# Prompt and sample attention in one loop of 16 slots, sample rows on four column tiles

**Trace summary.** The page is one execution under the profiler, slowest core; times in us unless marked ns, Lnnn a source line. Parts: engine busy times, 40 slices in busy tenths (PEclk is TensorE's granted clock), DMA queues, the critical chain, the costliest instruction groups (busy, mean ns, idle before and its releaser), DMA issues.

```text
span 2624.5 us, 34102 instructions
## 1 busy us (share of the span) xinstructions
PE 2349.7 (90%) x13630; PEld 2007.8 (77%) x13630; DVE 1180.7 (45%) x1696; ACT 856.9 (33%) x1314; POOL 132.4 (5%) x149
## 2 busy tenths in 40 slices
PE   7999898879999999899678889898499999999991
PEld 5775533559999998799567667676499999999991
DVE  1335312042322322566568833302265656656574
ACT  0123311032211212433244413101355555555553
POOL 2000000000000000000023310000200000000001
PEclk9999999889999999899878889899599999999995
DMA  4205256066313321122145522113356766777665
GB/s 130 80 1 165 65 173 201 12 237 238 105 55 81 87 67 49 48 80 82 47 138 149 165 91 64 48 49 96 108 197 216 240 218 221 243 228 240 212 227 168
DMA packets 298948, 349.17 MB, mean 133 GB/s; under 512 B 10951, under 2 KB 253911, under 8 KB 298795
## 3 DMA queue, kind: packets, MB, share of 16 engines
q1 hardware_dynamic: 285574, 299.67, 36.5%
q0 software_dynamic: 12768, 47.49, 4.9%
q10 hardware_dynamic: 504, 0.60, 0.1%
HBM read 299.87 MB, written 47.85 MB: 132 GB/s over the span
## 4 chain that ended last, share of the span: by engine, by line
PE 83%; DVE 7%; ACT 3%; DMA 3%; issue 2%; POOL 1%; SPq 0%; POOLq 0%; DVEq 0%; ACTq 0%
PE ps L722 19%; PE ps L931 16%; PE ps L1194 9%; PE ps L1176 8%; PE ps L948 8%; PE ps L1178 6%; PE ps L907 2%; PE ps L862 2%; PE ps L1179 1%; DMA ring<-cs_rows 1%; PE ps L741 1%; PE ps L736 1%; PE ps L1016 1%; PE ps L822 1%; PE ps L811 1%
## 5 line engine op out<-in xcount | busy, mean ns | idle before, releaser
L722 PE MATMUL ps<-xT,ring 128*128 128x288 f32 (+1 forms) x1184 | 296.9, 414 | 12.7 <-issue 6.5
L722 PEld LDWEIGHTS ps<-xT,ring 128*128 128x128 f32 (+1 forms) x1184 | 225.9, 191 | 82.1 <-issue 10.0
L1176 PE MATMUL ps<-xgs,blk_hi 128*128 128x384 f32 x1232 | 245.8, 338 | 2.8 <-DVE xgs L2110 2.8
L1176 PEld LDWEIGHTS ps<-xgs,blk_hi 128*128 128x128 f32 x1232 | 220.8, 189 | 3.5 <-issue 3.0
L2105 DVE TENSOR_TENSOR blk_lo<-arena,blk_hi 128x2048 fp32r<-128x2048 f32 (+1 forms) x98 | 197.6, 2023 | 33.1 <-ACT blk_hi L1509 33.1
L1798 DVE TENSOR_TENSOR fw_l<-ring,fw_h 128x1024 fp32r<-128x1024 f32 (+1 forms) x60 | 79.8, 1332 | 288.7 <-ACT fw_h L1353 288.7
L1353 ACT ACTIVATE fw_h<-ring 128x1024 fp32r<-128x1024 f32 (+1 forms) x60 | 68.8, 1149 | 405.2 <-PE ps L931 333.5
L722 PE MATMUL ps<-arena,ring 128*128 128x288 f32 x768 | 191.7, 414 | 9.0 <-DVE arena L2025 7.3
L1194 PE MATMUL ps<-blk_hi,hs 128*128 128x512 f32 x704 | 193.7, 393 | 0.0
L722 PEld LDWEIGHTS ps<-arena,ring 128*128 128x128 f32 x768 | 148.9, 194 | 51.9 <-DVE arena L2025 8.1
L1178 PEld LDWEIGHTS ps<-xgs,blk_lo 128*128 128x128 f32 x1408 | 182.5, 192 | 0.0
(11 more groups left out here) (447 smaller groups left out, 3647.1 us busy)
## 6 DMA issues: line engine op xcount, KB each, us to landing
arena<-in_moe_w SPq DMA_DIRECT2D x76, 1024.0 KB, 5.5
ring<-in_moe_w SPq DMA_DIRECT2D x50, 1024.0 KB, 5.4
ring<-in_ssd_w_in SPq DMA_DIRECT2D x48, 512.0 KB, 4.6
ring<-in_ffn_w SPq DMA_DIRECT2D x44, 512.0 KB, 5.2
ring<-in_cache_k SPq DMA_DIRECT2D x64, 256.0 KB, 3.0
arena<-in_cache_v SPq DMA_DIRECT2D x64, 256.0 KB, 3.0
arena<-in_moe_w SPq DMA_DIRECT2D x24, 512.0 KB, 4.1
sorted_x<-ring POOLq DMA_DIRECT2D x1, 10752.0 KB, 36.7
```

The source lines that it names most:

```text
L722: last = mmul(ps[0:M, bank + 2 * j + h, 0:HALF], slot[:, k, j * P:j * P + M], X[:, k0 + k, HALF * h:HALF * (h + 1)], start=(k0 + k == 0), ...
L1176: mmul(o[:, 0:2 * CAP], wh[:, k, :], xgs[:, k, :, :].rearrange("p u n -> p (u n)"), start=(k == 0), stop=False)
```

**Timings so far.**

| | us |
|---|---|
| median of 3 runs (2621.8 to 2630.84) | 2624.99 |
| the profiled execution | 2625.98 |
| its span, first to last instruction | 2624.5 |
| PE busy, of the span | 2349.7 |
| DVE, ACT, POOL busy | 1180.7, 856.9, 132.4 |
| bytes read from memory | 299.87 MB |
| mean granted clock of TensorE | 0.935 |

**Computes.**

```python
# prompt: causal softmax attention over the 512 prompt tokens (two blocks of 256)
p = jax.nn.softmax(lo, axis=-1);  out = einsum('bqhk,bkhd->bqhd', p, v_own)
# sample: 1024 past tokens in 8 cache pages of 128, found through page_table
kp = cache_k[page_table].reshape(Bn, past, H, D);  vp = cache_v[page_table].reshape(Bn, past, H, D)
means = mean of each 256-token block of kp;  s = einsum(q, means)
idx = top 3 of the 4 blocks, by s, for each query and head
out = softmax over the chosen blocks and the new tokens, times V
```

**Patch.** Both attentions run in one loop of 16 slots and a tail of 5 (`for s in range(NA + 5)`), on every engine in an order written out by hand.

- A slot does one quad of K pages for the sample side, and for the prompt side two heads (a pair `hp = s % 4`) of one query block `qt = s // 4`. Every fourth slot (6, 10, 14, 18) also finishes a sample round: its transposes, its product with V; its result is turned back two slots later.
- Sample scores: instead of 64 output partitions that four head pairs fill in turn, each head pair has 32 output partitions of its own (`ps[32 * t:32 * t + 32]`), that is one of four column tiles. The product with V is cut in the same way: per page and head pair 128 columns of V instead of 512 for all heads.
- Prompt scores use all 128 partitions of q, with the other head's half zeroed (`qz`, written by POOL), the division of the prompt weights moves from DVE to POOL, and `weighted` alternates between two column tiles of 64.
- Sample scores are copied to SBUF first (`raw_out`), so that the softmax works there and PSUM is free.
- L1's last two units alternate with the token transposes. K quads 0 to 3 load as soon as L1 has left their ring slot, V of round 0 from `lru_end`. V of the last round goes into the K pages' memory, L2's weights into the memory of the other V pages, and the first feed-forward weights can follow at once.

```diff
+            def keys(s, t):
+                f = 4 * s + t
+                if t == 0:
+                    pe.wait_ge(k_in[s % 4], 16 * QUAD * (s // 4 + 1))
+                if f >= 2:
+                    pe.wait_ge(kt_dve if t % 2 else kt_act, f // 2)
+                for pg in range(QUAD):
+                    last = tr(ps[:, 7 if t % 2 else 4, pg * P:(pg + 1) * P], k_pages[s % 4][:, pg, t * P:(t + 1) * P], ident[:])
...
+                for hh in range(2):
+                    mmul(ps[:, hh, 0:w], qz[:, s % 4, hh, :], proj[:, 4 + hp, 0:w], start=True, stop=False)
+                    last = mmul(ps[:, hh, w - P:w], ident[:], qk_mask[:], start=False, stop=True)
...
+                        last = mmul(ps[r:r + 64, 3, 0:P], v_tok[:, c, hp * P + r:hp * P + r + 64], ppt[:, hh, c * P:(c + 1) * P],
+                                    start=(c == 0), stop=(c == qt))
...
+                    last = mmul(ps[32 * t:32 * t + 32, 5 + half, :], qa[t][:, pr, b2, :], kt[n % 2][:, t, :], start=(b2 == 0), stop=(b2 == 1))
...
+                            last = mmul(ps[32 * t:32 * t + 32, 3, b2 * P:(b2 + 1) * P], p_sT[:, c, 32 * t:32 * t + 32], v,
+                                        start=(c == 0), stop=(c == NPAGES))
...
+            for s in range(NA + 5):
+                now, before_ = s < NA, 1 <= s < NA + 1
+                pr = soft_pr(s)
+                if now:
+                    keys(s, 0)
+                    keys(s, 1)
+                    scores(s)
+                if back_pr(s) is not None:
+                    back(back_pr(s))
+                if pr is not None:
+                    turn_s(pr, 0)
+                if now:
+                    keys(s, 2)
+                    keys(s, 3)
+                if pr is not None:
+                    turn_s(pr, 1)
+                if 2 <= s < NA + 2:
+                    weighted(s - 2)
+                if pr is not None:
+                    turn_s(pr, 2)
+                if before_:
+                    turn(s - 1, 0)
+                if now:
+                    quad_scores(s)
+                    if s % 4 == 3:
+                        own_scores(s // 4)
+                if before_:
+                    turn(s - 1, 1)
+                if pr is not None:
+                    weighted_s(pr)
...
+            for n in range(NA):
+                k_load(n)
+                if n in (0, 10, 14, 15):
+                    for j in range(4):
+                        v_load((0, 10, 14, 15).index(n), j)
```

More of the change, by code:

```diff
@@ L424, in _ @@
             sp.wait_ge(in_pages, 16)
[L425 to L439, removed]
@@ L783, in _, with tokens @@
             pe.wait_ge(gi_ok, LT)
[L784 to L795, removed]
+            def tokens(n):
+                b = TOK_BANK[n]
                 for c, (m, c0) in enumerate(CHUNKS):
@@ L798, in _, with copied @@
                 last.then_inc(kvt_tr, 1)
+            def copied(n):
+                pe.wait_ge(free["l1"], n + 3)
+                pe.wait_ge(free_act1, n + 3)
+            for n in range(L1_GATES, 8):
+                unit("l1", n, L1_BANK[n], [part(C_L1 + n)], xT)
+            copied(6)
+            tokens(0)
+            tokens(1)
+            for n in (8, 9):
+                copied(n - 1)
+                unit("l1", n, L1_BANK[n], [part(C_L1 + n)], xT)
+                for u in (2 * n - 14, 2 * n - 13):
+                    pe.wait_ge(kvt_up, u - 1)
+                    pe.wait_ge(kvt_up_a, u - 1)
+                    tokens(u)
@@ L799, in _ @@
+            copied(9)
+            tokens(6)
+            tokens(7)
             pe.wait_ge(kvt_up, 8)
             pe.wait_ge(kvt_up_a, 8)
[L803 to L812, removed]
@@ L826, in _ @@
[L826 to L838, removed]
@@ new lines, in own_scores @@
+            def own_scores(pr):
+                pe.wait_ge(out_up, OUTS["own", pr])
+                for b2 in range(2):
+                    for t in range(AT):
+                        mmul(ps[32 * t:32 * t + 32, 3, 0:NS], qa[t][:, pr, b2, :], proj[:, 4 + t, SEQ:T], start=(b2 == 0), stop=False)
+                for t in range(AT):
+                    last = mmul(ps[32 * t:32 * t + 32, 3, 0:NS], expand[:, pr, 32 * t:32 * t + 32], seq_maskT[:], start=False, stop=True)
+                last.then_inc(out_mm, 1)
@@ L1343, in _, with keys_out @@
-            act.wait_ge(kv_out, 64)
+                f(dst[0:NS, NCH, (n % 4) * P:(n % 4 + 1) * P], ps[0:NS, TOK_BANK[n] + 1, 0:P], ACT.Copy).then_inc(kvt_up_a, 1)
+            l1(6)
+            act.wait_ge(dve_step.sem, dve_step["lru_end"])
+            for n in range(7, 10):
+                l1(n)
+                tokens(2 * n - 14)
+                tokens(2 * n - 13)
+            tokens(6)
+            tokens(7)
+            def keys_out(s, t):
+                if t == 0 and s >= 2:
+                    act.wait_ge(qs_mm, s - 1)
+                act.wait_ge(kt_mm, 4 * s + t + 1)
+                f(kt[s % 2][:, t, :], ps[:, 4, :], ACT.Copy).then_inc(kt_act, 1)
```

533 lines of the change are left out of this document (318 added, 215 removed).

**After the run.** Faster: a run takes 5.0% less time than it did.

The changed kernel takes 2492.57 us (median of 4 runs, 2490.26 to 2493.87) against 2623.65 of the kernel before on the same chip: ratio 0.9495, 95% interval 0.9475 to 0.9514. Forecast were 2497 us and a range from 2467 to 2545. The profiled execution took 2493.13 us with a span of 2491.3, and L2's first matmul starts at 353.33 us, 133.5 earlier than before. From there to the end of the span both kernels take the same: 2491.3 - 353.33 = 2138.0 and 2624.5 - 486.79 = 2137.7. The whole gain lies ahead of L2.

What follows compares the result with a forecast made beforehand. PE, using half its array and waiting behind each round, was taken as the bound. Start 206, slots 131 and tail 21 put L2 at 358 us against 486.8, 129 less: 2497 us, range 2467 to 2545.

Steps and rivals of the forecast that it cites:

- Four tiles: Sample scores and V product: four column tiles run side by side, a quarter of today's price; V taken at 4.5 us.
- The second bound: A round's product with V: at 0.030 us for each record and weight load, 288 records would take 8.7 us.
- the paid-in-full row of two tiles: Line 1042 of layer 1: 20 records on two alternating column tiles in 1.21 us, 1.9 fold, taken as full gain.
- PE as the bound: In the 16 slots PE needs 116 us, more than any other engine; with waits and clock the slots take 131.
- the rival of the engines' turns: In the slots the other engines' turns set the pace, not PE: 2535 us in all; chance 0.15.
- The sums of the others: Busy time of the other engines in slots and rounds: DVE 78 us, ACT 68, POOL 33, all under PE's 116.
- The clock in the slots: A loss of 5 us charged to the slots, as prompt attention lost at a granted clock of 0.94.
- The tail: After slot 15 the last round runs alone from ranking to turning back: 21 us, against 31.2 today.
- Costed at nothing: Slot start, page and L2 loads, and feed-forward copies behind L2 are hidden; uncovered, start and copies cost 5 us each.
- nothing changes: Behind L2, after the moved feed-forward copies, the stretches take the same time as before.

Runs made afterwards that it cites:

- the repeat: The changed kernel run once more, unaltered, beside later runs on the same chip: 2491.39 us, ratio 0.9488.
- Serial V: Changed kernel with the product of sample weights with V doing all nine matmuls of one column tile before the next tile: 2525.46 us, ratio 0.9614.
- serial quads: Changed kernel with each quad's 512-column score products cut into four of 128, sent one after the other to the same column tile: 2502.08 us, ratio 0.9543.
- the split: Changed kernel with PE, ACT and DVE doing the 16 prompt slots first and the 16 sample slots after them: 2541.29 us, ratio 0.9682.

**Why the prediction was right.**

The mechanism and nearly every term came out; the sum was 358 us for L2 and 353.33 was measured. The terms missed in both directions: the slots began 1.6 us earlier than charged and took 6.5 less, the tail took 3.4 more. That they cancel in part is luck; the range would have held either alone.

- **Four tiles.** Quads 1.00 us (priced 0.895), V 4.07 (priced 4.5, bounds 4.0 to 8.7). The second bound, 0.030 us for each of 288 records and loads, did not apply. Taking the end of the range that the paid-in-full row of two tiles pointed to was right, though no row showed four. The Trainium skill, "TensorE: Matmul & The Clock Gate", section "Measured speedup vs the span model", lists 3.07 fold for four row tiles and 2.38 for three column tiles. That section has no row for four column tiles; this trace shows 3.6 and 3.9 fold for four of 32, more than either.
- **PE as the bound.** Work of PE put back arrives at L2 almost whole (36.4 of 36.4, 21.3 of 22), so the rival of the engines' turns is out as the pace. It is there as a residue: PE stands for 14.4 us of the slots (124.5 less 110.1), where 10.5 were charged, and DVE's work put back arrived too (7.9 for 7.5), most of it by way of PE's clock. The sums of the others came out at or under the price, up to L2: DVE 77.1 us (78), ACT 61.9 (68), POOL 31.8 (33). That DVE was busy for less than half of the prompt attention is a misreading: 40.99 of 79.7 is 51%; no sum used it.
- **The clock in the slots.** 5 us were charged; the granted clock was 1.00, so none were lost in this execution (the repeat fell to 0.96 up to the first product with V). This and the longer waits nearly cancel; the slots took 124.5 against 131 since PE's busy time was 110.1, not 116. About 3 us of the difference were counted twice: the last transposes of prompt weights and the last two products with V run in the tail (330.89 to 335.8), but stand in both sums.
- **The tail** is the step that was mis-sized: 21 forecast, 24.4 measured. I had the chain's pieces and 1 us for the clock, but not that the last ranking stands on DVE behind `turned(15)`, whose weights POOL divides first (2.04 us from 330.04), nor how far the clock would fall (0.79). The runs give both: the place of the ranking with the three banks 3.3 to 3.7 us, the clock 3.1.
- **Costed at nothing.** The loads are hidden with and without own buffers. The feed-forward copies that moved behind L2 cost nothing: the layer norm's stretch takes 30.9 us and took 31.0 before (553.6 to 584.6).
- **Behind L2**, "nothing changes" holds in the sum only. L2 is 2.9 us shorter (63.9 against 66.8), since it now starts at the upper clock (before, the granted clock was 0.50 in its first 3.2 us), and the rest is 3.2 longer; from L2 to the end the two executions of the changed kernel differ by 2.2.

What part has the gain? Serial V costs 36.4 us, serial quads 21.3, and both still overlap some tiles; the split costs 52.1. The sum of the three, 109.8, is under 133.5, and the parts need not add up; the rest (the token transposes among L1's units, the zeroed halves of q, the scores copied to SBUF) wasn't taken apart.

**What to carry to other kernels.**

Where a matmul leaves output partitions unused, and neighbours can go to other column tiles, alternate them product by product; here nearly the whole factor of four came (3.6 and 3.9). In a serial tail, ask of each engine's written order what stands ahead of the late step and who waits for what it passes: moving the ranking ahead of everything gained nothing, even with three banks; between two copies, with three banks, the tail was 3.3 to 3.7 us shorter. And read small changes at the first instruction behind the changed part, not at the end: stretches that nobody touched moved by 13 us.

**What the runs showed of the hardware.**

- Products for other column tiles start while those of an earlier line on a busy tile still wait: sixteen products, four in a row for each tile, took 2.37 us in place of 3.58, and L975 records lie among L966's. The Trainium skill, "TensorE: Matmul & The Clock Gate", section "The mechanism", says that matmuls start and end strictly in the order of the program. By the recorded starts this run differs from that, and also from the statement in the first section that PE runs strictly in the order written.
- The granted clock fell behind waits of PE (5.83 us in the tail; 1.77 and 0.68 one after the other in slot 5 with the division on DVE), and 32 transposes that nobody reads kept it up (1.00 against 0.76) and made the tail 3.1 us shorter. The Trainium skill, "TensorE: Matmul & The Clock Gate", section "HAM oscillation — how this bites in real kernels", says that PE's waits bring the clock down and make the work behind them slow; these runs agree (the first half of the last product 3.43 us, the second 1.92). Forty-four in the first gap alone were not enough: behind them PE was busy for 1.61 of 3.50 us, and in the row behind that the clock was 0.57. Nearly the same waits did not always do the same: behind 1.63 and 0.15 us in slot 5 the clock stayed up in one execution of the changed kernel, behind 1.64 and 0.15 it fell in the other.
- Stretches far behind a change take different times, in kernels that are the same there and in executions of one kernel. From its first matmul's start to its last, the feed-forward took 446.5 and 444.0 us in the two profiled executions of the changed kernel, and 439.7 with the quads one tile at a time. Part of it is the granted clock (in the first 22 us 0.69, 0.76 and 0.75), but part is not: at a clock of 1.00 in all, 861 matmuls ran in 111.6 us in the run of the quads and in that with the ranking moved and PE kept busy, 839 or 840 in the other twelve profiles, the kernel before among them. What decides it wasn't found.
